# Handing the last output-norm stages of each head over to the next head's loop

## What was changed

`hgrn` now stops after iteration 17 (`NIT = NGRP + 2`), takes whatever is left of its filler, and returns the stages that are still to come (s2 to s5 of the last quad) to its caller. The caller gives them to the next head, which records s2 in its iteration 0 and the others in its later iterations. The last head records its remaining stages itself, behind the rest of its filler. An assertion is added that the gate buffer z, which s5 reads, has not been rewritten in the meantime. The arithmetic stays as it was.

```diff
--- before.py
+++ after.py
@@ -642,6 +642,8 @@
     def onorm_stages(h, par, po, Rpo, t0, n, ssq_bank=None, ssq_col=0, bufidx=0):
         ob_ = bufidx
         ver = {}
+        zres = hb_res("z", par, t0, n)
+        ver["z"] = [r_.w for r_ in zres]
         osb_, Rosb = osb[ob_], R_osb[ob_]
         osq_, Rosq = osq[ob_], R_osq[ob_]
         rsd_, Rrsd = rsd[ob_], R_rsd[ob_]
@@ -679,39 +681,50 @@
 
         def s5():
             assert Rtno.w == ver["tno"], "tno clobbered"
+            assert [r_.w for r_ in zres] == ver["z"], "z clobbered"
             S.op("dve", lambda e: e.tensor_tensor(
                 out=oz[:, h, t0:t0 + n], in0=tno_[:, 0:n], in1=HB[("z", par)][:, t0:t0 + n], op=ALU.mult),
                  reads=[Rtno] + hb_res("z", par, t0, n), writes=[R_oz[h]])
 
         return s1, s2, s3, s4, s5
 
-    def hgrn(h, filler=iter(())):
+    def hgrn(h, filler=iter(()), carry=None, last=False):
         par = h % 2
         qT, kT, khT = HB[("q", par)], HB[("k", par)], HB[("kh", par)]
         pUb = [pbank[bu][:].rearrange("p (c v) -> p c v", v=128) for bu in B_U]
         sched = {}
         lnexp_pending = []
+        if carry is not None:
+            for it_c, items in carry[0].items():
+                sched.setdefault(it_c, []).extend(items)
+            lnexp_pending.extend(carry[1])
 
         def at(it, fn):
             sched.setdefault(it, []).append(fn)
 
         def sched_onorm(it, po, Rpo, t0, n, **kw):
-            s1, s2, s3, s4, s5 = onorm_stages(h, par, po, Rpo, t0, n, **kw)
-            s1()
-            at(it + 1, s2)
-            at(it + 1, lambda: lnexp_pending.append((it + 3, s3, it + 3, s4, s5)))
+            st_ = onorm_stages(h, par, po, Rpo, t0, n, **kw)
+            st_[0]()
+            at(it + 1, ("onorm2", st_))
 
         def flush_lnexp(it, force):
             keep = []
             for item in lnexp_pending:
-                due, s3, _, s4, s5 = item
+                due, st_ = item
                 if force or it >= due:
-                    s3()
-                    at(it + 2, s4)
-                    at(it + 3, s5)
+                    st_[2]()
+                    at(it + 2, st_[3])
+                    at(it + 3, st_[4])
                 else:
                     keep.append(item)
             lnexp_pending[:] = keep
+
+        def run_item(it, item):
+            if isinstance(item, tuple) and item[0] == "onorm2":
+                item[1][1]()
+                lnexp_pending.append((it + 2, item[1]))
+                return None
+            return item()
 
         def pumpf(it):
             try:
@@ -904,11 +917,11 @@
         emit_vm(0)
         emit_vm(1)
         emit_U(0)
-        NIT = NGRP + 8
+        NIT = NGRP + 2
         for it in range(NIT):
             rounds = []
-            for fn in sched.pop(it, []):
-                res = fn()
+            for item in sched.pop(it, []):
+                res = run_item(it, item)
                 if isinstance(res, tuple) and res[0] == "round":
                     rounds.append(res[1])
             if it < NGRP:
@@ -934,11 +947,25 @@
                 emit_oT(it - 2, it)
             pumpf(it)
             flush_lnexp(it, False)
-            if it >= NGRP + 2 and not sched and not lnexp_pending:
-                break
-        assert not sched and not lnexp_pending, (sched, lnexp_pending)
         out_events.append(S.dma("sp", lambda e: e.dma_start(out=nh_prompt[h, :, :], in_=sall[1][:, 3, :]),
                                 "o_nhp", reads=[R_sall[1][3]]))
+        for _ in filler:
+            pass
+        if last:
+            it = NIT
+            while sched or lnexp_pending:
+                for item in sched.pop(it, []):
+                    run_item(it, item)
+                flush_lnexp(it, False)
+                it += 1
+                assert it < NIT + 20
+            return None
+        carry_s = {}
+        for it_c, items in sched.items():
+            assert it_c >= NIT
+            carry_s[it_c - NIT] = items
+        carry_l = [(due - NIT, st_) for due, st_ in lnexp_pending]
+        return carry_s, carry_l
 
     B_BANKS = [0, 1, 2, 3, 4, 5, 6, 7]
 
@@ -1166,6 +1193,7 @@
             pass
         full = (nh_lim == NH) and not KSTOP.startswith("A")
         b0_started = False
+        carry_ = None
         for h in range(nh_lim):
             if h + 1 < nh_lim:
                 filler = fillA(h + 1)
@@ -1178,9 +1206,7 @@
                 b0_started = True
             else:
                 filler = iter(())
-            hgrn(h, filler)
-            for _ in filler:
-                pass
+            carry_ = hgrn(h, filler, carry_, last=(h == nh_lim - 1))
         if KSTOP.startswith("A"):
             return
         if not b0_started:
```

## The program it belongs to

```python
o, S_new = hgrn_mix(heads(qa), heads(k_in), heads(i_in.astype(jnp.float32)),
                    heads(log_f), S0.astype(jnp.float32), lead, chunk)
o = o.transpose(0, 2, 1, 3)
o = o * lax.rsqrt(jnp.mean(o * o, axis=-1, keepdims=True) + EPS) * hgrn_norm.astype(jnp.float32)
o = o.reshape(N, L, N_HEADS * HEAD_V).astype(h.dtype) * jax.nn.silu(z_a)
y_a = o @ w_a
```

## The kernel as it stood

| quantity | before |
|---|---|
| time, median of 3 runs | 1444.06 us (1441.7 to 1444.7) |
| the profiled execution: time, and span of its slowest core | 1447.79 us, 1446.7 us |
| TensorE matmul busy | 1005.1 us, 69% |
| VectorE busy | 733.9 us, 51% |
| ScalarE busy | 579.3 us, 40% |
| GpSimd busy | 272.5 us, 19% |
| mean granted TensorE clock, slowest core | 0.840 |

### One profiled run, no edit

One profiled execution on the slowest core, in us unless ns is written; L12 is line 12 of the kernel. 1 busy time (PEld: TensorE's weight loads), 2 busy tenths in 40 slices (PEclk: granted clock), 3 DMA queues, 4 the chain that ended last, 5 costly groups with the idle time before them and its releaser, 6 DMA issues.

```text
span 1446.7 us, 20842 instructions; the slowest of 8 cores (1424.4 to 1446.7 us)
## 1 busy us (share of the span) xinstructions
PE 1005.1 (69%) x6296; PEld 562.3 (39%) x6296; DVE 733.9 (51%) x1595; ACT 579.3 (40%) x1169; POOL 272.5 (19%) x295
## 2 busy tenths in 40 slices
PE   0256656566566665666656818878888899999595
PEld 0234324243243432434333404444444455555242
DVE  1534664656746566465664754555555332333166
ACT  2445575645756457564663331111111112111063
POOL 3001414114042140422304220000000110010110
PEclk9998777768777687777867858999999999999898
DMA  8430131221302213022023033333333353341467
GB/s 118 131 87 9 16 70 13 30 54 16 70 13 30 53 16 70 13 30 54 2 60 29 16 39 29 29 30 30 30 30 30 49 56 30 30 48 19 91 191 248
DMA packets 148290, 72.75 MB, mean 50 GB/s; under 512 B 106834, under 2 KB 140626, under 8 KB 148164
## 3 DMA queue, kind: packets, MB, share of 16 engines
q0 software_dynamic: 103360, 35.79, 21.4%
q1 hardware_dynamic: 44820, 35.62, 8.2%
HBM read 81.15 MB, written 17.51 MB: 68 GB/s over the span
## 4 chain that ended last, share of the span: by engine, by line
PE 53%; ACT 14%; DVE 13%; DMA 9%; issue 8%; SPq 1%; DVEq 1%; POOL 1%; ACTq 0%; POOLq 0%
PE pb L477 36%; PE pb L1042 8%; PE pb L532 4%; DMA wp<-w_in 4%; DVE r L853 4%; DMA y_prompt<-r 2%; DMA r<-x_prompt 2%; ACT r L864 1%; PE pb L840 1%; ACT r L554 1%; ACT r L565 1%; DVE r L772 1%; DVE r L457 1%; ACT r L666 1%; DVE r L1136 1%
## 5 line engine op out<-in xcount | busy, mean ns | idle before, releaser
L477 PE MATMUL pb<-xnT,wp 128*128 128x416 bf16 x2880 | 614.8, 374 | 79.8 <-DMA wp<-w_in 60.8
L477 PEld LDWEIGHTS pb<-xnT,wp 128*128 128x128 bf16 x2880 | 299.0, 106 | 358.1 <-issue 181.3
L853 DVE SCALAR_TENSOR_TENSOR r<-r,egl,pb 128x128 f32<-128x128 f32 x512 | 177.0, 346 | 90.6 <-DVE r L853 22.9
L831 POOL TENSOR_TENSOR r<-r,bmask 128x512 bf16<-128x512 bf16 x128 | 139.8, 1100 | 422.4 <-PE pb L840 187.1
L306 POOL DMA_DIRECT2D wp<-w_in x80 | 71.6, 907 | 398.4 <-PE pb L477 326.9
L840 PE MATMUL pb<-r 128*128 128x512 bf16 x128 | 61.9, 496 | 89.6 <-DVE r L853 73.2
L960 ACT ACTIVATE r<-pb 128x416 f32<-128x416 f32 x40 | 20.7, 517 | 181.6 <-PE pb L477 105.1
L1068 DVE SCALAR_TENSOR_TENSOR r<-r,pb 128x416 f32<-128x416 f32 x40 | 23.5, 587 | 120.1 <-PE pb L1042 120.1
L968 DVE TENSOR_TENSOR r<-r,pb 128x416 f32<-128x416 f32 x40 | 23.5, 588 | 118.4 <-PE pb L477 117.6
L1062 ACT ACTIVATE r<-pb 128x416 f32<-128x416 f32 x40 | 20.7, 517 | 154.9 <-PE pb L477 154.9
L864 ACT ACTIVATE r<-r 128x384 bf16<-128x384 f32 x128 | 65.7, 513 | 40.6 <-DVE r L853 36.5
(11 more groups left out here) (144 smaller groups left out, 1398.1 us busy)
## 6 DMA issues: line engine op xcount, KB each, us to landing
wp<-w_in POOLq DMA_DIRECT2D x80, 256.0 KB, 5.6
r<-x_prompt SPq DMA_DIRECT2D x16, 512.0 KB, 3.6
r<-state_hgrn SPq DMA_DIRECT2D x16, 512.0 KB, 5.3
nh_sample<-r SPq DMA_DIRECT2D x16, 512.0 KB, 3.3
r<-x_prompt POOLq DMA_DIRECT2D x16, 512.0 KB, 6.0
y_prompt<-r SPq DMA_DIRECT2D x16, 512.0 KB, 3.9
wp<-w_a POOLq DMA_DIRECT2D x8, 256.0 KB, 6.0
wp<-w_b POOLq DMA_DIRECT2D x8, 256.0 KB, 4.1
```

The costliest lines, as they stand in the source:

```text
L477: S.op("pe", lambda e, k=k, pt=pt, wt=wt, b=b: e.matmul(pt, wt[:, k, :], xnT[:, k, b * BL:(b + 1) * BL], start=(k == 0), stop=(k == 7)), r ...
L831: S.op("pool", lambda e: e.tensor_tensor(out=vm4[vb][:, :].rearrange("p (c v) -> p c v", v=128), in0=vtm[par][:, g + 1:g + 2, :].broadcast ...
L853: S.op("dve", lambda e, c=c, src=src, col=col: e.scalar_tensor_tensor(out=sall[gp][:, c, :], in0=src, scalar=egl[par][:, col:col + 1], in1 ...
```

## Forecast, written ahead of the run

The prediction took waits in recorded order between heads, not any engine's work, as the bound. Per seam 6.7 - 1.5 + 0.5 = 5.7 us, times seven 40 us, gave 1404 us, range 1390 to 1423 us.

## On the chip

Run time went down by 2.8%.

The changed kernel takes 1403.97 us (median of 8 runs, 1400.43 to 1408.76) against 1444.38 us for the kernel before (median of 8 runs, 1439.86 to 1450.10). The ratio is 0.9722, with a 95% interval of 0.9701 to 0.9743: 40 us, or 2.8%, faster. Executions in which the cores of one die ran at a lower clock and took over 5% longer are left out of every median and ratio here.

The account below looks back on a forecast made before the run.

Parts of the forecast that it names:

- forecast: 3.5: End of a head: recording the four remaining v projections before s2 removes TensorE's 3.60 us wait for ScalarE, about 3.5 us.
- forecast: 3.2: Next head's first copy: with s3 to s5 gone it follows the transpose at once, saving about 3.2 us of TensorE's wait.
- What was given back: Iterations 2 to 5 of the next head: moved s3, s4 and s5 cost 1.5 us of their 2.75 us per seam.
- the forecast's half microsecond: First 16 projection matmuls after a seam: a faster clock could give 2.2 us, of which 0.5 us was counted.
- The forecast's doubt: Projection matmuls after the seam: the slow-clock stretch may only move, so 0.5 us of 2.2 us was counted.
- The last head's tail: End of the last head: its remaining stages, now behind its filler, were taken as even.
- forecast 6.7: Seam between two heads: removing both waits was to save 6.7 us per seam.
- The forecast's way to a slower kernel: Next head: two table switches and returning waits give back 8.3 us per seam, near 1455 us; slower by over 0.2%: 0.03.

## Afterwards

### Why the prediction was right

The prediction was 1404 us, and 1403.97 us was measured; its mechanism held. Its terms were each off by a few tenths of a microsecond per seam, and their errors cancelled. The match to 0.03 us is luck: single runs of the changed kernel range from 1400.4 to 1408.8 us.

**The main cause: two separate waits in recorded order at the seam between two heads.** The kernel was faster because independent work no longer stood behind the output norm of a head's last quad (its last four groups of 128 tokens). Averaged over all cores and seams of heads 1 to 6, moving the channel sum (s2, on TensorE) behind the v projections of the next head shortened the stretch of those projections from 13.57 to 10.48 us, 3.1 us (forecast: 3.5). Taking the last stages (s3, Ln and Exp on ScalarE; s4 and s5, multiplications on VectorE) out of the way of the next head's first copy shortened the stretch from its transpose to its first product from 4.03 to 0.69 us, 3.3 us (forecast: 3.2). That they are two waits, and not one that would reappear, is shown by doing each alone: the v projections first with nothing carried took 1419.1 us, s3 to s5 carried with s2 in its old place 1423.6 us, the whole change 1404.0 us, the kernel before 1444.4 us.

The Trainium skill says that ScalarE, VectorE and GpSimd take their instructions strictly first in, first out (page "Perfetto Trace Analysis", section "Tensor Engine Instruction (MATMUL, LD_WEIGHTS)"). The trace agrees: at the seam between heads 0 and 1 of the kernel before, VectorE stood idle for 10.50 us before s4, while the copy recorded behind it had its data 2 us before s4 began.

**What was given back was rightly expected, and about its size.** The moved Ln, Exp and two multiplications of the last quad were charged at 1.5 us per seam. With them left out, a head took 81.98 us in place of 83.86 us, 1.9 us less, of which about 0.25 us are the clock: the first 16 projection matmuls took 4.66 us in place of 2.98 us in 3 of 48 heads there, in 10 of 48 in the change. Of the 1.9 us, 1.5 us lie in front of the next head's own Ln: ScalarE's part is on the path almost in full (0.69 + 0.63 us), VectorE's two multiplications hardly at all.

The change moved more than the forecast counted. s4 and s5 of the third quad, which also stood at the end of the head before, run in the next head too, and there the s5 of the third and of the last quad take 1.85 and 1.46 us, where each took 0.69 us before; what slows them there was not tried. Up to the first Ln this cost little: with only the last quad's stages left out that stretch was 12.61 us, against 12.52 us in head 0, which inherits nothing.

**The clock was worth more than the forecast's half microsecond.** With 16 extra matmuls in the idle seam of the kernel before, the projections behind it ran at the 2.4 GHz level (granted clock 1.00 between heads 0 and 1, where it was 0.56 before), and that kernel took 1432.6 us, a ratio of 0.9910 (0.9875 to 0.9946). Per head this is 1.4 us, 89.81 to 88.41 us: 0.35 us were gained up to the first projection, 1.71 us from there to the first Ln, and 0.67 us came back before the v projections. The forecast's doubt was that the slow stretch may only move. Whether the 0.67 us are that is not shown: the mean granted clock of the stretch in which they came back was 0.72 before and 0.73 with the extra matmuls. In the change itself the stretch up to the first Ln was 14.12 us; without the 1.32 us of the moved Ln and Exp that is 12.80 us against 14.23 us before, so about 1.4 us of clock are in its gain too. Here as well the stretch behind it grew, by 0.78 us, and 0.52 us of that stayed with the last quad's stages left out. The Trainium skill says that the loop nest decides whether matmuls stay at the higher clock (page "TensorE: Matmul & The Clock Gate", section "Loop structure matters more than you think"). The added matmuls, which took away idle time of TensorE and no wait, agree: the 16 projection matmuls behind them took 2.97 us, where they had taken 4.1 to 5.3 us.

**The last head's tail was even, its loop was not.** The forecast took the tail as even, and from the last state update to the end the cores took 588.9 us before and 588.1 us after, in the mean. It left out what the last seam's gain would run into: the last head's loop took 2.4 us longer in the mean of the cores (77.9 to 80.3 us from its first copy to its last state update). Its filler, the convolution branch that is interleaved with its loop, needs weights, and the first matmul that reads them starts 10 to 14 us after they are issued, before and after; the start of the head got 4.1 us shorter, and the mean wait for weights behind it 2.4 us longer, 6.4 us in place of 4.0 us. More than half of what the last seam won was lost again in the loop behind it.

**The sum.** Heads 1 to 6 gained 5.95 us each, head 0 gained 3.4 us, the last head's start 4.1 us and its loop lost 2.4 us: 35.7 + 3.4 + 4.1 - 2.4 = 40.8 us. The mean span of the eight cores fell by 41.1 us in the profiled executions, the median time of the slowest core by 40.4 us. The forecast of 5.7 us per seam, seven times, came to 40 us. Per head the two waits gave 6.4 us (forecast 6.7), the stages took back 1.6 us (forecast 1.5), and what is left, 1.1 us, is the clock's gain less the growth behind it (forecast 0.5).

**The forecast's way to a slower kernel did not come about.** It had the carried Ln and Exp fall between the next head's SiLU and Tanh steps and cost two more table switches per head, and the waits come back in front of the state updates; its 8.3 us per seam were worked out from no row. These are the groups of table loads of Ln after the change (line, engine, operation, count, busy us, mean ns, idle before):

```profile
L554 ACT ACT_TABLE_LOAD x18 | 23.1, 1283 | 0.3
...
L668 ACT ACT_TABLE_LOAD x15 | 19.2, 1283 | 0.3
```

Together 33, where L554 and L666 had 24 + 8 = 32 before; the loads of the SiLU and Tanh lines (L513, L517) stayed at 24 and 7. The six projections are recorded before the carried Ln comes due, so it only takes over a switch that the gate arithmetic needed anyway. Nor did the waits come back: from the first projection to the first v projection a head took 70.2 us, 0.7 us more than the 69.5 us before.

**What stays open.** Per head, the two halves done alone save 3.89 and 3.45 us, 7.3 us together, the change 5.95 us. The largest single part of the difference, 0.6 of 1.4 us, lies in the stretch up to the first Ln, where in the change 10 of 48 heads still took 4.66 us in place of 2.98 us for their first 16 projection matmuls; why these did was not tried. Nor was it tried why the stretch before the v projections grew by 0.5 to 0.8 us in each kernel whose matmuls at the start of the head ran faster.

### What to carry to other kernels

Look at the seam of a loop for a row whose idle time is ended by another engine while independent work is recorded behind it; where engines take their work in recorded order, handing the last stages to the next round frees that time without making anything faster. Count each wait by itself, charge the moved stages only where their engine is on the path in the new place, and look at the clock of the matmuls that follow an idle seam. In the last round, ask what the sooner start runs into: here it was a weight load that had not been issued any sooner relative to it.

### What was not expected

Adding work helped: 16 unused matmuls of 3.63 us in each seam made the kernel before 0.9% faster, since the 16 projection matmuls behind them took 2.97 us in place of 5.26 us in the seam between heads 0 and 1, at a granted clock of 1.00 in place of 0.56.

In the profiled executions of all six kernels, the slowest core was the one whose TensorE waited longest in total for weights. These are two rows of TensorE's waits on the slowest core after the change (us in total, times, longest us):

```profile
PE pb L477 <- DMA wp<-w_in: 62.8, 8, 18.9
...
PE pb L662 <- ACT r L656: 36.3, 17, 3.7
```

The 62.8 us are the longest of its eight cores (47.8 to 62.8 us); before, the slowest core had 60.8 us (48.6 to 60.8 us), and with the last quad's s3 to s5 left out 64.8 us. All eight of these waits on a core belong to the convolution branch, the first in the last head and seven behind it. The heads 0 to 6 run alike on all cores (582.8 to 586.2 us after the change), so it is most likely these waits that choose the core that is timed; no run took them away. With the last quad's s3 to s5 left out the heads got 10.4 us shorter and the median span of the cores 10.2 us, but the kernel took only 2.6 us less: with a spread of this size between cores, a gain of a few us is read from the stretch that was changed, not from the time of the slowest core alone. The other row, the wait for the squares in front of s2, is what was left of a wait of 62.3 us before.
